# Where the output matrix is staged, and where a final scaling stands: two changes in the order of a fused gMLP and HGRN2 layer

## The chip, the cores and the metric

The kernel runs on all 8 cores of one Trainium2 chip. Each core takes four of the 32 prompt sequences (2048 rows of 1024) and two of the 16 sample sequences (16 rows each); the cores share nothing. The metric is the device time of the slowest core in microseconds (us).

A core has five engines with queues of their own, each worked off in order: TensorE (PE, matrix products into eight PSUM banks), VectorE (DVE), ScalarE (ACT), GpSimd (POOL) and SyncE (SP, which here issues nearly all DMAs). They are tied together by semaphores alone, which the program writes out by hand.

## What is computed

The reference, cut to one layer and one batch row:

```python
shift, scale, gate = split(silu(c) @ w_ada + b_ada, 3)
h = rmsnorm(x, norm_g) * (1 + scale) + shift
u, v, ga, q, f, i, gb = split(h @ w_in)          # 7 parts of 512 columns
v = layernorm(v)                                  # per row, over 512
a_out = u * (masked_w_sp @ v + b_sp) * silu(ga)   # chunks of 128 rows, 4 groups
o = hgrn2(silu(q), f, i, S0)                      # 4 heads, state 128 x 128, blocks
b_out = rmsnorm(o, gnorm_g) * silu(gb)            # per head
x = x + gate * (concat(a_out, b_out) @ w_out)     # gate: 1024 numbers per sequence
y = rmsnorm(x, g_final) * (1 + scale_f) + shift_f
```

The kernel folds `gate` into the output matrix: WOG = w_out * gate, 1024 x 1024 in bfloat16, made once for each sequence from w_out in float32.

## The kernel before, in words

The rows of a core are worked in groups of 512; four groups make one sequence, 16 the four prompt sequences, and group 16 is the sample rows. The main loop runs over iterations `it` (lines 786 to 1484 hold the order for each engine). Iteration `it` does three groups at once: g = it (input product, activations, spatial gate), p = it - 1 (state recurrence, attention, output product, residual) and q = it - 2 (final norm and store), and it also prepares group g + 1 (square sums, XM, H, and the transposes into HT).

**PE** (`pe_iter`) runs v (4 banks), f, q, gb, ga, u, i of group g, each 8 products of 128 x 512 columns a bank; between them stand the state products ds, att, sp, o, ms of group p, and at the end the output products (out) of group p from MIXA, MIXB and WOG. Banks are taken in turn (`take`, line 289): a product that wants a bank waits until its last reader is done. So the third f product (f2) waits for VH of the first v bank, gb1 and gb3 for state steps (ST), u and the ms products for the u and sp steps of VectorE.

**VectorE** (`dve_iter`, line 1183) runs, in this order: the statistics of the four v banks (`dve_bn`, lines 1030 and 1031), NB (1039), then eight state steps ST (1106, four instructions each), the final scaling `dve_fin` of group q (1065), XM (1013) and H (1021) of group g + 1, the attention masks (1076), the u and sp steps (1114, 1126), scans (1143), the o normalisation (KT 1152, MIXB 1153), and the residual (1173). **GpSimd** (`pool_iter`) has RST (1370, 1373), then LNV and RSV (1359, 1363, from the statistics, needed by NB), then SBF (1400), the final addition Y (1381), LNS and RSTD (1349, 1352) of group g + 1, MIXA (1421), KI and QD (1432, 1434). **ScalarE** (`act_iter`) has the square sums (646, 661), the activations TH, VH (704), Q, SGB, SG, then Ln, squares and exponentials.

In iterations 5, 9 and 13 a new sequence's WOG is made, by eight products of VectorE (`dve_wout`, line 1055: WOG[k] = stage[k] * gate, 128 x 1024). In these the flag `late` holds. Before the change the w_out rows are staged in three slots of XU, where the rows of group g + 1 otherwise stand, and the gate in E. So in a late iteration the loads of group g + 1, its squares, RSTD, XM and H all stand later in the queues, behind the products. SP's order there is: KT transpose, three w_out loads, the gate, five more w_out loads (each behind the product that frees its slot), three XU loads, the stores y of group q, the X loads, the fourth XU load, the HT transposes. KT is needed by ds, HT by v of the next iteration.

The first sequence's WOG (iteration 1) is staged in X and the sample's in other tiles; the change leaves both as they are.

Of the kernel before, what the change touches and what calls it, by code (L numbers as in the profile page):

```python
# [57 lines left out]
def build():  # L58
# [197 lines left out]
    def wout_slot(sq, k):  # L256

        if sq == NSEQ:
            return [TH[:, :, 64:320], Q[:, :, 64:320], SG[:, :, 64:320], SHB[:].rearrange("p (a c) -> p a c", a=4)][k % 4]
        return X[:, k % 4, :] if sq == 0 else flat(XU[:, 2 * (k % 3):2 * (k % 3) + 2, :])  # L260

    def wout_ring(sq):
        return 4 if sq == 0 else 3 if sq < NSEQ else 4
# [14 lines left out]
    def gate_of(sq):  # L278
        return SHF[:] if sq == 0 else flat(E[:])
# [408 lines left out]
    def act_ga(act, g, cg):  # L688
# [32 lines left out]
    def act_ln(act, g, h):  # L721
# [4 lines left out]
        act.wait_ge(s_th.sem, s_th.at(g, h))  # L726
        if GR[g].smp:
# [58 lines left out]
    def act_iter(act, it):  # L786
# [3 lines left out]
        late = it % 4 == 1 and it > 1  # L790
        act_f(act, g, 0)
        act_vh(act, g)
        for h in (1, 2, 3):
            if not late:
                act_sq(act, g + 1, h - 1)
# [13 lines left out]
        if not late:  # L809
            act_sq(act, g + 1, 3)  # L810
        act_ga(act, g, 1)
        act_cast_f(act, it, 11)
        if late:
            act_sq(act, g + 1, 0)
            act_sq(act, g + 1, 1)
        act_ga(act, g, 2)
        act_ga(act, g, 3)
        if late:
            act_sq(act, g + 1, 2)
# [22 lines left out]
        if late:  # L842
            act_sq(act, g + 1, 3)
# [287 lines left out]
    def dve_scan(dve, g, h):  # L1131
# [51 lines left out]
    def dve_iter(dve, it):  # L1183
# [22 lines left out]
        if late:
            dve_st(dve, p, 4)
            dve_wout(dve, sq, 6)
            dve_st(dve, p, 5)
            dve_wout(dve, sq, 7)  # L1210
            dve_st(dve, p, 6)
            dve_st(dve, p, 7)
        else:
            dve_xm(dve, g + 1, 0)
            dve_st(dve, p, 4)
            dve_h(dve, g + 1, 0)
            dve_cast_f(dve, it, 2)
            dve_st(dve, p, 5)
            dve_xm(dve, g + 1, 1)
            dve_cast_w(dve, it, 3)  # L1220
            dve_st(dve, p, 6)
            dve_h(dve, g + 1, 1)
            dve_cast_f(dve, it, 4)
            dve_modr(dve, it, 0)
            dve_st(dve, p, 7)
# [38 lines left out]
        dve_xm(dve, g + 1, 2 if late else 3)  # L1264
        dve_h(dve, g + 1, 2 if late else 3)
# [178 lines left out]
    def pool_iter(pool, it):  # L1444
# [5 lines left out]
        late = it % 4 == 1 and it > 1  # L1450
# [428 lines left out]
```

## Time and profile before

| what | value |
|---|---|
| runs shown | 1349.67, 1356.44, 1515.72 us; median 1356.44 |
| profiled execution | 1353.29 us; span of the slowest core (6) 1351.7 us, of all cores 1339.2 to 1351.7 us |
| PE busy | 1181.5 us (87% of the span) |
| VectorE, ScalarE, GpSimd busy | 1000.9 us (74%), 734.9 us (54%), 766.3 us (57%) |
| DMA | 199.64 MB, mean 148 GB/s |
| chain that ended last | PE 39%, issue 17%, VectorE 16%, GpSimd 12%, DMA 11%, ScalarE 3% |

All numbers are of core 6. The page's busy shares are means over the prologue (about 260 us, in which the weights are loaded and cast), the iterations and the tail, which have different limits. To see what bounds the iterations one has to cut the span at their borders: the first v statistic of an iteration (line 1030) is such a border. The views below: busy time by stretch gives, for each stretch, its length, then busy us of each engine with its instructions, PE's granted clock (1.00 is 2.4 GHz), the DMA engines' busy share and GB/s. A timeline has start, length, engine, line, operation and what it writes from what, how many instructions were merged, and in brackets the idle time ahead of it with what ended that. The view by line has count, busy us and mean ns of one, then the idle time ahead of the group. A DMA row has KB each and the median us from issue to landing.

### The profile page before, as it was taken

The page shows a single profiled execution, that of the slowest core. Times are in us where ns is not written, and L with a number is a line of the kernel's source. Part 1 is how long each engine was busy: PE and PEld are TensorE (multiplying, and loading weights), DVE is VectorE, ACT ScalarE, POOL GpSimd, SP SyncE. Part 2 cuts the span into 40 slices and gives each one's busy share as a digit, 9 for nine tenths or more (in the row PEclk, how much of TensorE's full clock was granted, in tenths as well). Part 3 has the DMA queues.
Part 4 walks back from the last instruction along what each step waited for, and adds up shares of the span by engine and source line. Part 5 has one row for each costly group of instructions (what it writes and reads, how often), then busy time and mean ns, then how long its engine had stood idle before and what let it go on. Part 6 is the DMA issues. An engine that isn't in the chain of part 4 may idle for free.

```text
span 1351.7 us, 21490 instructions; the slowest of 8 cores (1339.2 to 1351.7 us)
## 1 busy us (share of the span) xinstructions
PE 1181.5 (87%) x6786; PEld 551.5 (41%) x6786; DVE 1000.9 (74%) x1460; ACT 734.9 (54%) x1261; POOL 766.3 (57%) x564
## 2 busy tenths in 40 slices
PE   2387876799999998999999988999999998999964
PEld 0133323344444444454545443444445443444431
DVE  1465547687888787887878779787878877876785
ACT  2135536356565736665666545465756465565663
POOL 0125513284748575675757475656667664746575
PEclk9989878899999999999999999899999999999977
DMA  9786584725352564345434563343525555333373
GB/s 279 247 238 198 157 256 123 211 87 117 141 135 84 138 214 145 90 147 119 141 94 148 130 220 89 88 145 97 170 63 172 164 172 140 136 72 125 81 205 131
DMA packets 161250, 199.64 MB, mean 148 GB/s; under 512 B 107306, under 2 KB 114474, under 8 KB 160116
## 3 DMA queue, kind: packets, MB, share of 16 engines
q1 hardware_dynamic: 160828, 197.16, 50.2%
q8 instruction: 59, 0.97, 0.3%
q10 hardware_dynamic: 312, 1.10, 0.3%
q14 instruction: 51, 0.42, 0.1%
HBM read 137.35 MB, written 35.45 MB: 128 GB/s over the span
## 4 chain that ended last, share of the span: by engine, by line
PE 39%; issue 17%; DVE 16%; POOL 12%; DMA 11%; ACT 3%; SPq 1%; POOLq 0%; DVEq 0%; ACTq 0%
PE bank L305 39%; POOL QD L1434 4%; POOL KI L1432 3%; DMA WOG<-w_ada 3%; DVE ST L1106 2%; DVE MIXB L1153 2%; DVE XU L1021 2%; DMA E<-modscr 2%; DMA X<-w_adaf 2%; DVE KT L1152 2%; DVE E L1143 1%; DVE XU L1013 1%; DMA XU<-xp 1%; DMA X<-w_in 1%; DVE WOG L1055 1%
## 5 line engine op out<-in xcount | busy, mean ns | idle before, releaser
L305 PE MATMUL bank<-HT,Win 128*128 128x512 bf16 (+1 forms) x2720 | 603.9, 374 | 41.6 <-ACT VH L704 17.2
L305 PEld LDWEIGHTS bank<-HT,Win 128*128 128x128 bf16 x2720 | 249.9, 99 | 328.3 <-issue 65.4
L305 PE MATMUL bank<-Win,HT 128*128 128x512 bf16 (+1 forms) x1048 | 242.5, 385 | 22.1 <-DMA HT<-XU 18.3
L1400 POOL TENSOR_TENSOR SBF<-ST,DEC 128x512 bf16<-128x512 f32 x124 | 200.5, 1621 | 67.2 <-DVE ST L1106 50.9
L1421 POOL TENSOR_TENSOR MIXA<-SG,KI 128x512 bf16<-128x512 f32 (+1 forms) x68 | 98.8, 1455 | 116.9 <-DVE KI L1126 116.9
L1381 POOL TENSOR_TENSOR X<-X,SHF 128x1024 f32<-128x1024 f32 x60 | 162.0, 2712 | 3.0 <-DVE X L1065 3.0
L1106 DVE SCALAR_TENSOR_TENSOR ST<-ST,DEC,bank 128x128 f32<-128x128 f32 x496 | 138.4, 338 | 33.5 <-PE bank L305 25.1
L305 PEld LDWEIGHTS bank<-Win,HT 128*128 128x128 bf16 (+1 forms) x1048 | 102.2, 99 | 140.7 <-issue 31.5
L305 PE MATMUL bank<-WOG,MIXA 128*128 128x512 bf16 x512 | 131.4, 395 | 30.6 <-DVE WOG L1055 16.8
L1432 POOL TENSOR_TENSOR KI<-TH,EI 128x512 bf16<-128x512 f32 x64 | 92.8, 1450 | 108.2 <-ACT EI L748 104.9
L1013 DVE SCALAR_TENSOR_TENSOR XU<-XU,RSTD,GB 128x1024 f32<-128x1024 f32 x64 | 117.9, 1843 | 11.8 <-DMA SHB<-modscr 6.9
L305 PE MATMUL bank<-WOG,MIXB 128*128 128x512 bf16 x512 | 126.2, 385 | 0.0
L1021 DVE TENSOR_TENSOR XU<-XU,SHB 128x1024 bf16<-128x1024 f32 x64 | 104.5, 1633 | 1.0
L1143 DVE TENSOR_TENSOR_SCAN E<-BM,EI 128x512 f32<-128x512 bf16 x64 | 94.2, 1473 | 12.8 <-ACT EI L733 12.8
L748 ACT ACTIVATE EI<-E 128x512 f32<-128x512 f32 (+1 forms) x68 | 41.2, 606 | 101.0 <-DVE E L1143 101.0
L1065 DVE SCALAR_TENSOR_TENSOR X<-X,RST,GF 128x1024 f32<-128x1024 f32 x60 | 87.7, 1463 | 9.0 <-POOL RST L1373 9.0
L1434 POOL TENSOR_TENSOR QD<-Q,E 128x512 bf16<-128x512 f32 x64 | 94.0, 1469 | 0.0
L686 ACT ACTIVATE SGB<-bank 128x512 bf16<-128x512 f32 (+1 forms) x68 | 38.9, 574 | 99.6 <-PE bank L305 99.6
L1173 DVE TENSOR_TENSOR X<-bank,X 128x512 f32<-128x512 f32 x120 | 75.8, 677 | 19.3 <-PE bank L305 19.3
L305 PEld LDWEIGHTS bank<-WOG,MIXA 128*128 128x128 bf16 x512 | 50.7, 101 | 96.3 <-issue 42.3
L1114 DVE TENSOR_TENSOR SG<-bank,SG 128x512 f32<-128x512 f32 (+1 forms) x68 | 44.4, 652 | 58.2 <-PE bank L305 57.2
L670 ACT ACTIVATE TH<-bank 128x512 f32<-128x512 f32 (+1 forms) x68 | 38.7, 583 | 89.6 <-PE bank L305 89.6
(158 smaller groups left out, 1523.9 us busy)
## 6 DMA issues: line engine op xcount, KB each, us to landing
XU<-xp SPq DMA_DIRECT2D x63, 512.0 KB, 6.0
X<-xp SPq DMA_DIRECT2D x60, 512.0 KB, 7.0
yp<-X SPq DMA_DIRECT2D x60, 512.0 KB, 3.6
XU<-w_out SPq DMA_DIRECT2D x24, 512.0 KB, 4.4
X<-w_ada SPq DMA_DIRECT2D x8, 1024.0 KB, 9.0
X<-w_adaf SPq DMA_DIRECT2D x8, 1024.0 KB, 7.5
X<-w_in SPq DMA_DIRECT2D x6, 1024.0 KB, 15.6
WOG<-w_in SPq DMA_DIRECT2D x5, 1024.0 KB, 15.3
```

The source lines that it names most:

```text
L305: return nc.tensor.matmul(out, lhsT, rhs, start=start, stop=True, skip_group_check=True)
L1013: nc.vector.scalar_tensor_tensor(v, v, RSTD[:TS, t:t + 1], two(GB[:TS, :]), ALU.mult, ALU.mult)._wait_ge(s_rstd.sem, s_rstd.at(g, t // 3)) ...
L1021: nc.vector.tensor_tensor(two(hx(t)[:TS]), xu(g, t)[:TS], two(SHB[:TS, :]), ALU.add)._wait_ge(s_xm.sem, s_xm.at(g, t)).then_inc(s_h.sem, 1)
L1065: nc.vector.scalar_tensor_tensor(xr(q, t), xr(q, t), RST2[:TS, t:t + 1], GFS if GR[q].smp else two(GF[:]), ALU.mult, ALU.mult)._wait_ge(s_ ...
L1106: i = nc.vector.scalar_tensor_tensor(ST[n % 2][:, h, :], S[:, h, :], dec[:, h:h + 1], b[:, h, :], ALU.mult, ALU.add)
L1143: nc.vector.tensor_tensor_scan(ev(E, g, h)[:, 0:T], (BMS if c.smp else BM)[:, 0:T], ev(EI, g, h)[:, 0:T], 0.0, ALU.mult, ALU.add)._wait_ge ...
L1173: nc.vector.tensor_tensor(xh, b[:TS, 0:512], xh, ALU.add)._wait_ge(s_out.sem, s_out.at(p, i)).then_inc(s_xr.sem, 1)
L1381: nc.gpsimd.tensor_tensor(xr(q, t), xr(q, t), SHFS if GR[q].smp else two(SHF[:]), ALU.add)._wait_ge(s_fin.sem, s_fin.at(q, t)).then_inc(s_ ...
L1400: nc.gpsimd.tensor_tensor(SBF[:, n, :, :], S[:], dec.unsqueeze(2).broadcast_to([128, 4, 128]), ALU.mult).then_inc(s_sbf.sem, 1)
L1421: nc.gpsimd.tensor_tensor(MIXA[:, g % 2, cg, 0:T], SG[:, cg, 0:T], SPb[:, cg % 2, GR[g].so:GR[g].so + T], ALU.mult)._wait_ge(s_spb.sem, s_ ...
L1432: nc.gpsimd.tensor_tensor(kiv(g)[:, h, 0:T], TH[:, h, 0:T], ev(EI, g, h)[:, 0:T], ALU.mult)._wait_ge(s_ei.sem, s_ei.at(g, h)).then_inc(s_k ...
L1434: nc.gpsimd.tensor_tensor(qdv(g)[:, h, 0:T], Q[:, h, 0:T], ev(E, g, h)[:, 0:T], ALU.mult)._wait_ge(s_ee.sem, s_ee.at(g, h)).then_inc(s_qd. ...
```

## The change

The w_out rows of the second to fourth sequence are staged in two halves of SG, in EI and in E (a ring of four); the gate stands in MIXB, read as 1024 float32 numbers. So XU stays free, and every special order under `late` is dropped: square sums, RSTD, XM, H and XU loads of group g + 1 stand where they stand in ordinary iterations. The products are spread over VectorE's queue. The first two w_out loads and the gate are issued at the end of iteration 4, 8 and 12: the loads when MIXA is done, the gate when the out products are. ScalarE's writes into SG and EI and VectorE's first scan wait for the products that read these tiles.

In every iteration, `dve_fin(q, 0)` now stands behind the fourth statistic (before: between the third and the fourth), H of the third tile behind the third attention mask (before: ahead of it) and `dve_fin(q, 3)` behind the fourth mask (before: ahead of it).

```diff
-        return X[:, k % 4, :] if sq == 0 else flat(XU[:, 2 * (k % 3):2 * (k % 3) + 2, :])
+        return X[:, k % 4, :] if sq == 0 else flat((SG[:, 0:2, :], SG[:, 2:4, :], EI[:], E[:])[k % 4])
...
     def gate_of(sq):
-        return SHF[:] if sq == 0 else flat(E[:])
+        return SHF[:] if sq == 0 else flat(MIXB[:]).bitcast(F32)
...  act_ga
+        if g > 1 and g % 4 == 1 and cg % 2 == 0:
+            act.wait_ge(s_wog.sem, 8 * (g // 4) + 5 + cg // 2)
...  act_ln
+        if g > 1 and g % 4 == 1 and h == 0:
+            act.wait_ge(s_wog.sem, 8 * (g // 4) + 7)
...  dve_scan
+        if g > 1 and g % 4 == 1 and h == 0:
+            dve.wait_ge(s_wog.sem, 8 * (g // 4) + 8)
...  dve_iter
         for t in range(4):
-            if t == 3:
-                dve_fin(dve, q, 0)
+            if t >= 2:
+                dve_wout(dve, sq, t - 2)
             dve_bn(dve, g, t)
+        dve_fin(dve, q, 0)
         dve_nb(dve, g)
         dve_cast_w(dve, it, 2)
-        late = sq >= 0
-        if late:
-            dve_wout(dve, sq, 0)
-            dve_wout(dve, sq, 1)
         for n in range(4):
             dve_st(dve, p, n)
             if n == 1:
                 dve_fin(dve, q, 1)
+                dve_wout(dve, sq, 2)
             if n == 3:
+                dve_wout(dve, sq, 3)
                 dve_fin(dve, q, 2)
-            if late:
-                dve_wout(dve, sq, 2 + n)
...
+        dve_xm(dve, g + 1, 0)
+        dve_st(dve, p, 4)
+        dve_wout(dve, sq, 4)
+        dve_h(dve, g + 1, 0)
...
+        dve_xm(dve, g + 1, 1)
...
+        dve_st(dve, p, 6)
+        dve_wout(dve, sq, 5)
+        dve_h(dve, g + 1, 1)
...
         dve_att(dve, p, 0)
-        if not late:
-            dve_xm(dve, g + 1, 2)
+        dve_xm(dve, g + 1, 2)
         dve_att(dve, p, 1)
-        if not late:
-            dve_h(dve, g + 1, 2)
+        dve_wout(dve, sq, 6)
         dve_att(dve, p, 2)
-        dve_fin(dve, q, 3)
+        dve_h(dve, g + 1, 2)
         dve_att(dve, p, 3)
+        dve_fin(dve, q, 3)
+        dve_wout(dve, sq, 7)
...  sp_gate
-            sp.wait_ge(s_qd.sem, s_qd.done(4 * sq))
-            sp.wait_ge(s_dec.sem, s_dec.done(4 * sq))
+            sp.wait_ge(s_out.sem, s_out.done(4 * sq - 1))
...  sp_wout
-            sp.wait_ge(d_ht[k].sem, d_ht[k].done(4 * sq + 1))
             if k == 0:
-                sp.wait_ge(d_ht[3].sem, d_ht[3].done(4 * sq + 1))
+                sp.wait_ge(s_mixa.sem, s_mixa.done(4 * sq))
+            if k == 2:
+                sp.wait_ge(s_ki.sem, s_ki.done(4 * sq))
+            if k == 3:
+                sp.wait_ge(s_qd.sem, s_qd.done(4 * sq))
+                sp.wait_ge(s_dec.sem, s_dec.done(4 * sq))
...  sp_program
             sp_kt(sp, p)
             if g % 4 == 3:
                 sp_gb(sp, g // 4 + 1)
+            if sq:
+                sp_wout(sp, sq, 2)
+            for t in range(3):
+                sp_xn(sp, g + 1, t)
+                if sq and t < 2:
+                    sp_wout(sp, sq, 3 + t)
+            if sq:
+                for k in range(5, 8):
+                    sp_wout(sp, sq, k)
+            sp_xn(sp, g + 1, 3)
             for t in range(4):
                 sp_y(sp, q, t)
             sp_x(sp, p)
...
+            if it % 4 == 0:
+                sp_wout(sp, it // 4, 0)
+                sp_wout(sp, it // 4, 1)
             sp_ht(sp, g + 1)
+            if it % 4 == 0:
+                sp_gate(sp, it // 4)
```

The lines that left with `late` in ScalarE's, VectorE's, GpSimd's and SP's orders (square sums, XM, H, RSTD, loads at their late places) are not all shown.

## Rows read from the trace of the kernel before

**Rows 1.** Busy time by stretch: iteration 4; late iterations with the one behind.

```profile
400.06:469.58 69.52, 68.60 (x405) 32.76 (x404) 56.84 (x86) 43.23 (x75) 47.22 (x33) 1.00 0.43 118
469.58:621.40 151.82, 141.13 (x809) 66.13 (x808) 122.10 (x176) 86.49 (x149) 94.65 (x64) 0.98 0.48 143
760.45:917.24 156.79, 144.18 (x809) 67.05 (x808) 122.42 (x175) 86.70 (x149) 94.23 (x64) 0.96 0.47 138
1056.29:1205.67 149.38, 139.31 (x809) 65.59 (x808) 122.11 (x176) 86.32 (x149) 95.04 (x64) 0.99 0.48 145
```

**Rows 2.** Waits of PE, whole span: total us, times, longest us.

```profile
PE bank L305 <- ACT VH L704: 17.2, 11, 3.6
```

**Rows 3.** Timeline of PE, iterations 4, 5 and 10: start, length, [idle before, releaser].

```profile
409.79 3.61 PE L305 MATMUL bank<-HT,Win 128*128 128x512 bf16 x16 [0.81 <-ACT VH L704]
...
478.10 0.40 PE L305 MATMUL bank<-IB,KT 64*128 64x128 bf16 x8
...
495.40 3.51 PE L305 MATMUL bank<-HT,Win 128*128 128x512 bf16 x8 [2.81 <-DVE ST L1106]
...
532.90 4.39 PE L305 MATMUL bank<-WOG,MIXA 128*128 128x512 bf16 x12 [3.62 <-DVE KT L1152]
...
854.50 6.57 PE L305 MATMUL bank<-HT,Win 128*128 128x512 bf16 x16 [2.97 <-ACT VH L704]
```

**Rows 4.** Timeline of VectorE, iteration 4: statistics, final scaling, NB, last residual step.

```profile
401.78 0.70 DVE L1030 BATCH_NORM_STATS2 STATS<-bank 128x6 f32<-128x512 f32 x1 [0.81 <-PE bank L305]
...
403.51 0.70 DVE L1030 BATCH_NORM_STATS2 STATS<-bank 128x6 f32<-128x512 f32 x1 [0.81 <-PE bank L305]
...
404.34 1.26 DVE L1065 SCALAR_TENSOR_TENSOR X<-X,RST,GF 128x1024 f32<-128x1024 f32 x1
405.53 0.69 DVE L1030 BATCH_NORM_STATS2 STATS<-bank 128x6 f32<-128x512 f32 x1
...
407.84 0.99 DVE L1039 SCALAR_TENSOR_TENSOR NB<-MV,RSV 128x4 f32<-128x4 f32 x1 [1.40 <-POOL RSV L1363]
...
467.85 0.69 DVE L1173 TENSOR_TENSOR X<-bank,X 128x512 f32<-128x512 f32 x1 [0.93 <-PE bank L305]
```

**Rows 5.** Timeline of GpSimd in iteration 4, between statistics and NB.

```profile
406.52 0.19 POOL L1359 TENSOR_SCALAR LNV<-MV 128x4 f32<-128x4 f32 x1 [3.18 <-DVE MV L1031]
406.80 1.01 POOL L1363 TENSOR_TENSOR RSV<-LNV,NHALF 128x4 f32<-128x4 f32 x1
```

**Rows 6.** Timeline of VectorE in iteration 3, third final scaling.

```profile
345.89 1.28 DVE L1065 SCALAR_TENSOR_TENSOR X<-X,RST,GF 128x1024 f32<-128x1024 f32 x1
```

**Rows 7.** Timeline of GpSimd in iteration 3, beside it.

```profile
346.27 0.95 POOL L1349 TENSOR_SCALAR LNS<-SS 128x3 f32<-128x3 f32 x1 [0.63 <-ACT JUNK L646]
```

**Rows 8.** Timeline of VectorE in late iteration 5.

```profile
477.36 0.17 DVE L1039 SCALAR_TENSOR_TENSOR NB<-MV,RSV 128x4 f32<-128x4 f32 x1 [1.41 <-POOL RSV L1363]
```

**Rows 9.** DMA issues in short stretches from 480, 762, 467, 453 us.

```profile
XU<-w_out SPq DMA_DIRECT2D x1, 512.0 KB, 3.7
...
E<-modscr SPq DMA_DIRECT2D x1, 512.0 KB, 9.1
...
KT<-KI SPq DMA_TRANSPOSE x1, 4.3
...
HT<-XU SPq DMA_TRANSPOSE x4, 3.7
```

**Rows 10.** Timeline of SP's issues at the start of iteration 5.

```profile
467.25 1.79 SPq L1607 DMA_TRANSPOSE KT<-KI  x1
```

**Rows 11.** VectorE by line, 409 to 438 and 438 to 450 us.

```profile
L1106 DVE SCALAR_TENSOR_TENSOR ST<-ST,DEC,bank 128x128 f32<-128x128 f32 x32 | 9.0, 338 | 1.9 <-PE bank L305 1.3 <-DVE ST L1106 0.5
...
L1114 DVE TENSOR_TENSOR SG<-bank,SG 128x512 f32<-128x512 f32 x4 | 2.7, 682 | 2.6 <-PE bank L305 2.6
```

**Rows 12.** VectorE by line in late iteration 5, 479 to 505 us.

```profile
L1055 DVE TENSOR_TENSOR WOG<-XU,E 128x1024 bf16<-128x1024 f32 x8 | 10.5, 1320 | 1.8 <-DMA E<-modscr 1.8
```

**Rows 13.** Timeline of ScalarE in iteration 4, fourth square sum.

```profile
432.87 1.06 ACT L646 ACTIVATE XU<-XU 128x1024 bf16<-128x1024 f32 x1 [1.10 <-DVE XU L1021]
```

More of the change, by code:

```diff
@@ L259, in wout_slot @@
             return [TH[:, :, 64:320], Q[:, :, 64:320], SG[:, :, 64:320], SHB[:].rearrange("p (a c) -> p a c", a=4)][k % 4]
-        return X[:, k % 4, :] if sq == 0 else flat(XU[:, 2 * (k % 3):2 * (k % 3) + 2, :])
+        return X[:, k % 4, :] if sq == 0 else flat((SG[:, 0:2, :], SG[:, 2:4, :], EI[:], E[:])[k % 4])
     def wout_ring(sq):
-        return 4 if sq == 0 else 3 if sq < NSEQ else 4
+        return 4
     wout_order = [k % wout_ring(sq) for sq in range(NSEQ + 1) for k in range(8)]
@@ L1200, in dve_iter @@
                 dve_fin(dve, q, 1)
+                dve_wout(dve, sq, 2)
             if n == 3:
+                dve_wout(dve, sq, 3)
                 dve_fin(dve, q, 2)
-            if late:
-                dve_wout(dve, sq, 2 + n)
         dve_cast_f(dve, it, 0)
[L1206 to L1225, printed above, removed]
+        dve_xm(dve, g + 1, 0)
+        dve_st(dve, p, 4)
+        dve_wout(dve, sq, 4)
+        dve_h(dve, g + 1, 0)
+        dve_cast_f(dve, it, 2)
+        dve_st(dve, p, 5)
+        dve_xm(dve, g + 1, 1)
+        dve_cast_w(dve, it, 3)
+        dve_st(dve, p, 6)
+        dve_wout(dve, sq, 5)
+        dve_h(dve, g + 1, 1)
+        dve_cast_f(dve, it, 4)
+        dve_modr(dve, it, 0)
+        dve_st(dve, p, 7)
         dve_att(dve, p, 0)
-        if not late:
-            dve_xm(dve, g + 1, 2)
+        dve_xm(dve, g + 1, 2)
         dve_cast_f(dve, it, 6)
         dve_att(dve, p, 1)
-        if not late:
-            dve_h(dve, g + 1, 2)
+        dve_wout(dve, sq, 6)
         dve_att(dve, p, 2)
-        dve_fin(dve, q, 3)
+        dve_h(dve, g + 1, 2)
         dve_cast_f(dve, it, 8)
@@ L1263, in dve_iter @@
             dve_wout(dve, 0 if it == 1 else -1, k)
-        dve_xm(dve, g + 1, 2 if late else 3)
-        dve_h(dve, g + 1, 2 if late else 3)
+        dve_xm(dve, g + 1, 3)
+        dve_h(dve, g + 1, 3)
         dve_scan(dve, g, 2)
@@ L1457, in pool_iter @@
         pool_y(pool, q, 0)
-        if not late:
-            pool_rstd(pool, g + 1, 0)
+        pool_rstd(pool, g + 1, 0)
         pool_cast_w(pool, it, 3)
@@ L1466, in pool_iter @@
         pool_y(pool, q, 2)
-        if not late:
-            pool_rstd(pool, g + 1, 1)
+        pool_rstd(pool, g + 1, 1)
         pool_y(pool, q, 3)
         pool_cast_w(pool, it, 5)
-        if late:
-            pool_rstd(pool, g + 1, 0)
         pool_mixa(pool, g, 0)
@@ L1479, in pool_iter @@
         pool_kq(pool, g, 1)
-        if late:
-            pool_rstd(pool, g + 1, 1)
         pool_kq(pool, g, 2)
@@ L1732, in sp_program @@
             g, p, q = it, it - 1, it - 2
-            late = it % 4 == 1
+            sq = it // 4 if it % 4 == 1 else 0
             sp_kt(sp, p)
@@ L1736, in sp_program @@
                 sp_gb(sp, g // 4 + 1)
-            if late:
-                for k in range(3):
-                    sp_wout(sp, g // 4, k)
-                sp_gate(sp, g // 4)
-                for k in range(3, 8):
-                    sp_wout(sp, g // 4, k)
-                for t in (2, 0, 1):
-                    sp.wait_ge(s_wog.sem, 8 * (g // 4) + (7, 8, 6)[t])
-                    sp_xn(sp, g + 1, t)
-            else:
-                for t in range(4):
-                    sp_xn(sp, g + 1, t)
+            if sq:
[8 more added lines that the diff above has]
+            sp_xn(sp, g + 1, 3)
             for t in range(4):
@@ L1751, in sp_program @@
             sp_x(sp, p)
-            if late:
-                sp_xn(sp, g + 1, 3)
             if q % 4 == 3:
```

19 lines of the change are left out of this document (2 added, 17 removed).

## The prediction

> **What bounds the kernel now.** I read the lengths of the iterations first. An ordinary iteration takes 69.52 us from one first v statistic to the next, with TensorE (PE) busy for 68.60 us of it at full clock. The three iterations that rescale the output matrix (5, 9 and 13, "late" in the code) and the one behind each take 151.82, 156.79 and 149.38 us a pair, where two ordinary ones take 139.04 [rows 1]. So the excess of the three pairs is 12.78 + 17.75 + 10.34 = 40.87 us. This is all that the change could win there. An ordinary iteration is PE from end to end, with one small hole: the third f product of iteration g needs the bank that the v activation (VH) empties, and PE stands 0.81 us for it. That wait occurs 11 times [rows 2], in each of the iterations 2, 3, 4, 6, 7, 8, 10, 11, 12, 14 and 15, and never in a late one. Second, PE's own timeline says what the late iterations lose [rows 3]: 2.81 us for a state bank (VectorE's ST steps are late, products stand between them), then 3.62 us for the third head's normalisation (KT, line 1152, behind the two XU scalings that were pushed there). Behind each of these PE also runs at half speed for a while: 8 matmuls took 3.51 us. Third, VectorE's and GpSimd's timelines [rows 4 to 8] say what is next in line.
>
> **First final scaling behind the fourth v statistic.** It touches every iteration from 2 on. Today the scaling (line 1065, 1.26 us) stands between the third and fourth statistics, so the fourth starts at 405.53 [rows 4]; with the scaling gone it starts one step of 1.73 us behind the third (401.78 to 403.51, hence 405.24), a gain of 0.29 us. The scaling then starts 0.83 us after it (as 404.34 after 403.51), at 406.07, and ends at 407.33. Today GpSimd takes up LNV 0.99 us after that statistic starts, needs 0.19 us, then RSV for 1.01 us, and VectorE's NB follows at 407.84 [rows 4, 5]. In the new order LNV becomes ready at 406.23, in the middle of the scaling. What happens there is shown elsewhere in this trace: the same kind of GpSimd step, LNS, came to 346.27 with this very scaling running since 345.89, and took 0.95 us where LNV takes 0.19, until 0.05 us after the scaling's end [rows 6, 7]. So LNV ends at 407.38, RSV runs (0.09 behind it, as today) from 407.47 to 408.48, and NB starts 0.03 later at 408.51: 0.67 us later than today. VH and PE's hole follow it: 0.81 becomes 1.48 us. Eleven iterations cost 11 x 0.67 = 7.4 us. Bounds: without the hold the scaling would run beside LNV and RSV, and each iteration would gain 0.29 us (-3.2 us in all).
>
> The Trainium skill, page "SBUF — State Buffer", section "SBUF: two separate sides", says that VectorE, with two SBUF inputs, and GpSimd, reading SBUF, share a port pair under an exclusive lock, and whichever starts first keeps it for its whole instruction. By that rule this part costs 7.4 us, by free overlap it gains 3.2 us; the trace agrees with the rule, 0.95 against 0.19 us.
>
> **Staging in SG, EI, E and the gate in MIXB.** Two w_out loads are issued on SP ahead of the four HT transposes of iteration 4 (8, 12). These take 3.7 us to land [rows 9], and PE has the 64 out products to do (64 x 0.216 = 14 us) between the last i product, which lets them start, and the first v product, which needs them; two loads more at the front of the queue cost some 4 us at most. I put nothing; if that cover were gone, v would wait. The gate is now issued when the out products end (the last residual step takes up the last of them at 467.85 [rows 4], so about 467.9), and stands ahead of the KT transpose, which moves from 467.25 [rows 10] to about 469.1 and takes 4.3 us [rows 9]; the state products need it at 478.10 [rows 3], so this is hidden by 4 us. A load standing alone took 3.7 us, a gate behind three loads 9.1 us [rows 9]. The first product can start behind the second statistic, 2.55 us into the iteration (1.72 + 0.83) and so at 472.1, and the gate may take 4.2 us. It stands alone at the head of the queue, so I take 3.7: no wait; 9.1 would be 4.9 us late, with the third and fourth statistics, NB, VH and PE queued behind it. The other loads go out between the XU loads at the start of the iteration. SP waits for the first four products among them, so the fourth XU load, the y stores and the X loads queue behind the fourth product; in an ordinary iteration the fourth XU load waits for the second XU addition anyway, which is later still. ScalarE's new waits (first and third gate activations, first Ln) ask for the fifth to seventh products, which by the places below are done before. GpSimd's two RSTD steps return to their ordinary places. Nothing for any of these; what they lose by being held is in the upper bound below.
>
> **What the late iteration still costs.** The six moved XU steps (three scalings, three additions) come back between the ST steps, so the 2.81 and 3.62 us waits lose their cause, and the half clock with them. But VectorE gets eight products on top of an ordinary iteration. The first two stand ahead of the third and fourth statistics: the first starts 2.55 us in, each moves the statistic behind it by 1.13 to 1.2 us, and the fourth statistic starts at 5.65, the scaling at 6.5; by the chain above NB ends at 9.1. In an ordinary one it ends at 8.8 (407.84 + 0.99 - 400.06): +0.3 us. (A memset stands where the next GpSimd product is otherwise, so NB is 0.17 and not 0.99 us [rows 4, 8].) The six others stand between there and the first u step. The eight took 10.5 us today, 1.32 each [rows 12], so 7.9 us. Against this VectorE's idle time in the stretch is 1.9 us [rows 11], of which some 1.1 waits for state products that come no earlier, and 2.6 us ahead of the four u steps [rows 11]; the copy that starts a sequence saves 0.4. The last sp step, whose bank PE wants at once, is then 0.3 + 7.9 - 0.8 - 2.6 - 0.4 = 4.4 us late. ScalarE has a second chain: the fourth square waits for the third XU addition (idle 1.10, [rows 13]) and stands ahead of three gate activations, Ln and the o squares. That addition has five products and one attention mask (0.6 us) ahead of it: 0.3 + 6.6 + 0.6 - 0.8 - 0.4 = 6.3 us. Between 4.4 and 6.3 I take 5.5 us for each late iteration. Lower bound: products of 1.13 us with all 4.5 us of idle time used, 0.3 + 6.8 - 4.5 - 0.4 = 2.2 us. Upper: each of the six products holds a GpSimd step, or is held, for the 0.76 us that LNS lost [rows 7], 4.4 + 4.6 = 9 us.
>
> **The sum.** The profiled run took 1353.3 us (span 1351.7 us and 1.6 around it). 1353.3 - 40.9 + 7.4 + 3 x 5.5 = 1336 us. That is 1.3% under the profiled run and 1.5% under the median of the runs shown, 1356.4. Something like 2% is what a measurement of this kernel can tell from no change.
>
> **Rivals.** *The products vanish in VectorE's idle time*, and the late iteration is 1 us over an ordinary one: 13.5 us less, 1322.5 us. For it: VectorE is busy 56.84 of 69.52 us [rows 1]. Against it: the idle time stands elsewhere, behind the sp steps, not in the stretch. 17%. *The change does not cost what LNV's hold says*: GpSimd slips in ahead of the scaling, and every iteration gains 0.29 us: 1336 - 7.4 - 3.2 = 1325 us. Against it: the scaling is ready 0.16 us ahead of LNV. 14%. *The gate lands late* (slower than before): the new order puts the product that waits for it ahead of two statistics. At 9.1 us, as at iteration 9 today, PE stands 4.8 us longer at the f product, and at such a hole the clock can fall: 16 matmuls then took 6.57 us, 3.61 at full clock would be 3 us less [rows 3]. Three times 4.8 + 3, on top of the forecast, is 1359 us. It decides from a landing 4.2 us after issue on. For it: the 9.1 us; against: that one was queued behind KT and three loads. 9%.
>
> **How the numbers follow.** The forecast has 60%; its own range, from its bounds, is 1327 to 1347 us. To hold 8 in 10 the range takes in the two faster rivals and a part of the slower: 1320 to 1352. Faster by over 2% (under some 1328 us): most of the first rival (15), half of the second (8), a tenth of the forecast (6), together about 0.30. Slower by over 2% is past 1380, which only a gate later than any shown, or a clock that falls at the 1.48 us holes, would reach: 0.04. Within 2%: 0.66.
>
> **What would show it.** In an ordinary iteration LNV near 1.1 us in place of 0.19, PE's VH wait 1.4 to 1.5 in place of 0.81 us, and a length near 70.2. If LNV stays at 0.19 the second step is wrong. In the late ones: no 3.62 us wait for KT; a length of 74 to 77 us; PE waits for ST, SG, KI or the o squares (JUNK) of together 4 to 6 us; the idle time ahead of the first product near zero, or else the gate is late. The iteration behind like an ordinary one. The forecast is wrong if the late iterations come out under 72 or over 79 us.

## The result: 0.5% faster, not 1.5%

| | before | after |
|---|---|---|
| median of 20 runs each | 1355.93 us | 1347.88 us |
| ratio, 95% interval | | 0.9948 [0.9927, 0.9968] |
| profiled execution; span of the slowest core | 1353.29; 1351.7 us (core 6) | 1339.92; 1338.3 us (core 0) |
| spans of the eight cores | 1339.2 to 1351.7 us | 1330.1 to 1338.3 us |
| PE, VectorE busy on that core | 1181.5, 1000.9 us | 1175.9, 995.0 us |
| first statistic of iteration 2 to the end of iteration 15, mean over cores | 1013.1 us | 1003.7 us |
| iterations 5, 9, 13, mean over cores | 79.55, 80.98, 78.62 us | 76.45, 76.46, 76.44 us |
| the iterations behind them, mean over cores | 72.36, 72.17, 72.10 us | 70.19, 70.19, 70.20 us |

The kernel is 7 us faster by the ratio, 8 by the medians, where 20 were forecast; that is below the 2% that the verdict goes by. The medians are over all 20 runs, the ratio over those in which no half of the cores ran at a lower clock. The last three rows are worked out from the first v statistic of each iteration on all eight cores. These leave out the prologue, which the change hardly touches and which is not the same length in two executions (before 257.6 us on average over the cores, after 254.8). In this stretch the change is worth 9.4 us.

Here are the stretches of the kernel after on core 6: iteration 4, late iteration 5 with its follower, and the last one, 15. The columns are those of [rows 1].

```profile
397.11:467.30 70.19, 68.59 (x405) 32.76 (x404) 56.23 (x85) 43.23 (x75) 48.40 (x33) 1.00 0.44 130
467.30:543.47 76.17, 69.40 (x405) 32.67 (x404) 67.67 (x91) 43.02 (x75) 48.88 (x32) 1.00 0.57 168
543.47:613.66 70.19, 68.59 (x405) 32.78 (x404) 55.71 (x85) 43.12 (x75) 45.68 (x32) 1.00 0.39 113
...
1187.24:1260.13 72.89, 70.40 (x406) 33.12 (x405) 47.20 (x79) 38.72 (x66) 42.00 (x31) 0.98 0.26 82
```

An ordinary iteration went from 69.52 to 70.19 us, on every core; the late pair from 151.82 to 146.36 us. In the late iteration VectorE is busy for 11.4 us more than in the ordinary one (67.67 against 56.23), and PE is busy for hardly more: it stands.

What PE waited for on the same core, over the whole span (us, times, longest), answers [rows 2]:

```profile
PE bank L305 <- ACT VH L706: 21.0, 14, 2.4
...
PE bank L305 <- DVE KT L1148: 8.4, 4, 2.6
...
PE bank L305 <- ACT JUNK L770: 6.6, 4, 1.8
```

The VH wait now comes in all 14 iterations, the late ones too. KT's went from 19.6 us in 8 waits, the longest 3.6, to 8.4 in 4: the 3.62 us waits of the late iterations are gone, and a wait for the o squares (JUNK) has come.

Iteration 4, VectorE and then GpSimd (start, length, [idle before, releaser]), against [rows 4, 5]:

```profile
403.12 1.26 DVE L1059 SCALAR_TENSOR_TENSOR X<-X,RST,GF 128x1024 f32<-128x1024 f32 x1
405.56 0.99 DVE L1033 SCALAR_TENSOR_TENSOR NB<-MV,RSV 128x4 f32<-128x4 f32 x1 [1.18 <-POOL RSV L1343]
```

```profile
403.29 1.14 POOL L1339 TENSOR_SCALAR LNV<-MV 128x4 f32<-128x4 f32 x1 [2.90 <-DVE MV L1025]
```

LNV starts 0.17 us behind the scaling and ends 0.05 us behind the scaling's end (404.43 against 404.38): 1.14 us where it took 0.19. PE's hole answers it:

```profile
407.51 3.61 PE L305 MATMUL bank<-HT,Win 128*128 128x512 bf16 x16 [1.48 <-ACT VH L706]
```

And these are all of PE's holes in late iteration 5 on core 6, against [rows 3]:

```profile
477.45 3.61 PE L305 MATMUL bank<-HT,Win 128*128 128x512 bf16 x16 [1.22 <-ACT VH L706]
...
494.62 0.38 PE L305 MATMUL bank<-QD,KI 128*128 128x128 bf16 x4 [1.66 <-DVE ST L1100]
...
500.16 0.38 PE L305 MATMUL bank<-QD,KI 128*128 128x128 bf16 x4 [1.48 <-DVE ST L1100]
...
515.81 0.86 PE L305 MATMUL bank<-JUNK,ONESM 128*128 128x512 bf16 x2 [1.60 <-ACT JUNK L770]
...
523.41 0.38 PE L305 MATMUL bank<-JUNK,ONESM 128*128 128x512 bf16 x1 [0.42 <-DVE SG L1108]
...
524.06 0.38 PE L305 MATMUL bank<-JUNK,ONESM 128*128 128x512 bf16 x1 [0.28 <-DVE KI L1120]
```

They add up to 6.66 us. Each also costs some 0.16 us of PE's busy time (69.40 against 68.59 us, with five holes more): a 512-column matmul that stands alone takes 0.38 us in these rows, each one of 16 in a row 0.22. With the 0.97 us that the old ordinary iteration spends on its one hole, 6.66 + 0.96 - 0.97 = 6.65, the length over 69.52.

### The profile page after: what moved, and what is told of

The parts are those of the page before. It is cut to its first block, busy times and chain, and to the rows that moved or that the text cites. A ratio compares the mean times of both kernels' runs of the same rounds, so it can differ in the third digit from the quotient of the medians.

```text
span 1338.3 us, 21487 instructions; the slowest of 8 cores (1330.1 to 1338.3 us)
## 1 busy us (share of the span) xinstructions
PE 1175.9 (88%) x6786; PEld 549.4 (41%) x6786; DVE 995.0 (74%) x1460; ACT 734.1 (55%) x1261; POOL 770.6 (58%) x564
## 4 chain that ended last, share of the span: by engine, by line
PE 37%; issue 21%; DVE 15%; POOL 14%; DMA 8%; ACT 3%; SPq 0%; POOLq 0%; DVEq 0%; ACTq 0%
PE bank L305 37%; POOL QD L1414 5%; POOL KI L1412 4%; DMA WOG<-w_ada 2%; DMA X<-w_adaf 2%; DVE ST L1100 2%; DVE MIXB L1149 2%; DVE E L1139 2%; DVE KT L1148 1%; POOL MIXA L1401 1%; DVE XU L1015 1%; POOL RST L1353 1%; DVE WOG L1049 1%; DVE XU L1007 1%; POOL RSV L1343 1%
## 5 line engine op out<-in xcount | busy, mean ns | idle before, releaser
L1380 POOL TENSOR_TENSOR SBF<-ST,DEC 128x512 bf16<-128x512 f32 x124 | 205.4, 1661 | 56.2 <-DVE ST L1100 52.9
L1361 POOL TENSOR_TENSOR X<-X,SHF 128x1024 f32<-128x1024 f32 x60 | 158.7, 2654 | 4.1 <-DVE X L1059 4.1
L1412 POOL TENSOR_TENSOR KI<-TH,EI 128x512 bf16<-128x512 f32 x64 | 89.1, 1392 | 108.8 <-ACT EI L752 105.5
L305 PE MATMUL bank<-WOG,MIXA 128*128 128x512 bf16 x512 | 128.6, 390 | 17.0 <-DVE WOG L1049 14.4
L1007 DVE SCALAR_TENSOR_TENSOR XU<-XU,RSTD,GB 128x1024 f32<-128x1024 f32 x64 | 120.7, 1886 | 7.7 <-DMA SHB<-modscr 5.9
L1169 DVE TENSOR_TENSOR X<-bank,X 128x512 f32<-128x512 f32 x120 | 76.1, 677 | 23.6 <-PE bank L305 23.6
L1015 DVE TENSOR_TENSOR XU<-XU,SHB 128x1024 bf16<-128x1024 f32 x64 | 92.3, 1443 | 0.7
L1414 POOL TENSOR_TENSOR QD<-Q,E 128x512 bf16<-128x512 f32 x64 | 88.1, 1377 | 0.0
L1024 DVE BATCH_NORM_STATS2 STATS<-bank 128x6 f32<-128x512 f32 (+1 forms) x65 | 45.3, 697 | 53.2 <-PE bank L305 53.1
```

The source lines that it names most:

```text
L305: return nc.tensor.matmul(out, lhsT, rhs, start=start, stop=True, skip_group_check=True)
L1007: nc.vector.scalar_tensor_tensor(v, v, RSTD[:TS, t:t + 1], two(GB[:TS, :]), ALU.mult, ALU.mult)._wait_ge(s_rstd.sem, s_rstd.at(g, t // 3)) ...
L1015: nc.vector.tensor_tensor(two(hx(t)[:TS]), xu(g, t)[:TS], two(SHB[:TS, :]), ALU.add)._wait_ge(s_xm.sem, s_xm.at(g, t)).then_inc(s_h.sem, 1)
L1169: nc.vector.tensor_tensor(xh, b[:TS, 0:512], xh, ALU.add)._wait_ge(s_out.sem, s_out.at(p, i)).then_inc(s_xr.sem, 1)
L1361: nc.gpsimd.tensor_tensor(xr(q, t), xr(q, t), SHFS if GR[q].smp else two(SHF[:]), ALU.add)._wait_ge(s_fin.sem, s_fin.at(q, t)).then_inc(s_ ...
L1380: nc.gpsimd.tensor_tensor(SBF[:, n, :, :], S[:], dec.unsqueeze(2).broadcast_to([128, 4, 128]), ALU.mult).then_inc(s_sbf.sem, 1)
```

## The experiments

Theory: the scaling behind the fourth statistic costs each ordinary iteration 0.67 us by holding LNV, and the late iterations cost what VectorE's eight products are late at the sp steps. Rivals: the scaling costs nothing, or the gate or ScalarE sets the late iterations. Ten kernels; the last two columns are lengths of iterations in the one traced execution of each, in us:

| kernel | median us | ratio to before, 95% | ordinary | late (gate in time) |
|---|---|---|---|---|
| after | 1347.88 | 0.9948 [0.9927, 0.9968] | 70.19 | 76.1 |
| e1: only the scaling moved | 1354.84 | 1.0007 [0.9978, 1.0037] | 70.19 | 79 to 83 |
| e2: after, scaling back | 1339.34 | 0.9879 [0.9857, 0.9902] | 69.52 | 76.4 |
| e3: after, scaling behind NB | 1344.72 | 0.9918 [0.9894, 0.9943] | 70.47 (69.70 in 4, 8, 12) | 76.3 |
| e4: six products cut | 1331.50, one profiled run | | 70.19 | 69.9 |
| f1: after, square later | 1342.90, one run | | 70.19 | 75.6 |
| f2: e2, SBF ahead of RST | 1336.42 | 0.9877 [0.9857, 0.9896] | 69.90 (69.12 in 4, 8, 12) | 76.4 |
| f3: products behind NB | 1343.44, one run | | 70.19 | 77.9 |
| f4: f2 and f1 | 1336.02 | 0.9875 [0.9853, 0.9897] | 69.90 (69.12 in 4, 8, 12) | 75.8 |
| g1: no wait for the gate | 1339.23, one run | | 70.19 | 76.1 |
| g2: e2 and f1 | 1335.44 | 0.9886 [0.9866, 0.9906] | 69.52 | 75.9 |

### The scaling alone, on the kernel before

```diff
         for t in range(4):
-            if t == 3:
-                dve_fin(dve, q, 0)
             dve_bn(dve, g, t)
+        dve_fin(dve, q, 0)
         dve_nb(dve, g)
```

> The kernel before, with the first final scaling alone moved behind the fourth v statistic. Theory (GpSimd's LNV is held until the scaling ends): ordinary iterations 70.19 us in place of 69.52, PE's hole at the third f product 1.48 in place of 0.81 us, LNV 1.15 in place of 0.19 us; iteration 15 longer by 0.7 to 2.4 us; in all 8 to 10 us slower than before (ratio 1.006 to 1.008). Rival (the 0.67 us come from the other moves: the third XU addition and the last scaling behind their masks, or SP's new order): ordinary iterations stay at 69.52 us, ratio 0.999 to 1.001.

Ordinary iterations took 70.19 us with a hole of 1.48, as said, and yet the time did not move. The iterations behind the late ones gave back what the others lost. There RST comes late (in iteration 5 ScalarE's last exponentials waited 4.90 us for VectorE's scan, and the squares that RST needs stand behind them); in the kernel before, the first scaling waited for RST and the fourth statistic waited behind the scaling. VectorE and PE of the kernel before, iteration 6:

```profile
556.15 1.28 DVE L1065 SCALAR_TENSOR_TENSOR X<-X,RST,GF 128x1024 f32<-128x1024 f32 x1 [2.37 <-POOL RST L1373]
557.35 0.69 DVE L1030 BATCH_NORM_STATS2 STATS<-bank 128x6 f32<-128x512 f32 x1
```

```profile
561.61 3.61 PE L305 MATMUL bank<-HT,Win 128*128 128x512 bf16 x16 [3.27 <-ACT VH L704]
```

And the same place in this kernel, where the statistic no longer stands behind it:

```profile
562.63 3.61 PE L305 MATMUL bank<-HT,Win 128*128 128x512 bf16 x15 [1.48 <-ACT VH L704]
```

These three iterations went from 72.36, 72.17 and 72.10 us to 70.40, 69.73 and 70.40 (means over cores), 6.1 us in all. About half of it is the earlier statistic: the third f product starts 9.98 us into these iterations on average, where it started at 10.93. The other half is TensorE's clock: the 16 matmuls behind that hole took 4.02 us on average where they had taken 5.10. In the kernel before they took more than the 3.6 us of the full clock in 21 of the 24 cases (three iterations, eight cores), here in 6; iteration 6 on core 6 is one of the few that kept it in both. The ordinary ones and iteration 15 lost 5.7, the late ones 0.25 in all; the stretch from iteration 2 to the end of 15 is 1012.9 us, 0.2 less than before. This credit is real in the kernel before. In the full change it is not to be had a second time: there the iterations behind are ordinary ones, by the staging alone.

### The scaling put back, in the kernel after

```diff
             if t >= 2:
                 dve_wout(dve, sq, t - 2)
+            if t == 3:
+                dve_fin(dve, q, 0)
             dve_bn(dve, g, t)
-        dve_fin(dve, q, 0)
         dve_nb(dve, g)
```

> The changed kernel, with the first final scaling put back between the third and fourth v statistics; all else as changed. Theory: ordinary iterations 69.52 us again, iteration 15 about 70.5; late iterations 75 to 76 us; 8 to 10 us faster than the changed kernel, ratio to before 0.986 to 0.990. Rival (other moves cost it): ordinary iterations stay at 70.19 us and the ratio at 0.995.

```profile
401.36:470.89 69.53, 68.18 (x397) 32.73 (x404) 56.23 (x86) 43.27 (x75) 47.20 (x33) 1.00 0.45 132
```

```profile
407.83 0.19 POOL L1340 TENSOR_SCALAR LNV<-MV 128x4 f32<-128x4 f32 x1 [3.16 <-DVE MV L1025]
```

This is iteration 4 on core 6, columns as above, and its LNV. The ordinary iteration is back at 69.5 us, its hole at 0.81 and LNV at 0.19; the late one stays (76.36 us). From iteration 2 to the end of 15 it takes 997.3 us, 6.5 less than after. So the change is two things: staging and spreading win some 16 us (ratio 0.988), and the moved scaling takes about 6.5 of them. The two other moves (H of the third tile, the last scaling) are among the 16; no run parts them from the staging.

### The scaling behind NB

```diff
             dve_bn(dve, g, t)
-        dve_fin(dve, q, 0)
         dve_nb(dve, g)
+        dve_fin(dve, q, 0)
```

> The changed kernel, with the first final scaling one step later still, behind NB. Theory (the hold): LNV and RSV run beside nothing, NB starts 0.96 us earlier than in the changed kernel, PE's hole is 0.52 us, ordinary iterations 69.23 us, 11 x 0.96 = 10.6 us less and late ones 0.5 to 1.2 us less: ratio to before 0.983 to 0.988. Rival (the scaling is in the way of the state steps wherever it stands): the hole moves to the state banks, and ordinary iterations stay at 69.5 to 70.2 us.

PE's holes in iteration 6 (core 6):

```profile
554.42 3.61 PE L305 MATMUL bank<-HT,Win 128*128 128x512 bf16 x15 [0.53 <-ACT VH L706]
...
595.38 0.38 PE L305 MATMUL bank<-JUNK,ONESM 128*128 128x512 bf16 x1 [0.79 <-DVE SG L1108]
596.04 0.38 PE L305 MATMUL bank<-JUNK,ONESM 128*128 128x512 bf16 x1 [0.28 <-DVE KI L1120]
```

LNV runs free and the hole falls to 0.53 us. But PE now waits at the end of the state products for VectorE's u and sp steps. This is the stretch of the iteration:

```profile
544.97:615.44 70.47, 68.33 (x397) 32.77 (x404) 58.76 (x85) 43.47 (x75) 45.22 (x32) 1.00 0.39 114
```

VectorE is busy for 58.76 us where it was 55.7 to 56.2. Its sum of work is not what makes the u steps late, as it still waits 1.14 us for PE's bank ahead of the first u step. Behind that, its two scans take 2.21 and 1.91 us where they took 1.21 and 1.22 in the same iteration of the kernel after. The first scan and GpSimd's MIXA beside it, here and then in the kernel after:

```profile
584.71 2.21 DVE L1139 TENSOR_TENSOR_SCAN E<-BM,EI 128x512 f32<-128x512 bf16 x1 [0.64 <-ACT EI L737]
584.55 1.29 POOL L1401 TENSOR_TENSOR MIXA<-SG,KI 128x512 bf16<-128x512 f32 x1
```

```profile
583.44 1.21 DVE L1139 TENSOR_TENSOR_SCAN E<-BM,EI 128x512 f32<-128x512 bf16 x1
583.60 2.13 POOL L1401 TENSOR_TENSOR MIXA<-SG,KI 128x512 bf16<-128x512 f32 x1 [1.07 <-DVE KI L1120]
```

The scan, earlier now, meets ScalarE's Ln, waits 0.64 us for it and comes 0.16 us behind MIXA, where it came 0.16 us ahead: now the scan is held. What is won at the f product is lost at the u steps. The rival was right that the gain comes back, but the hole moved to the u steps and not to the state banks, and most ordinary iterations are longer than its 70.2 us. In time this kernel and the kernel after cannot be told apart: their intervals overlap.

### Six products cut short

```diff
+            n = 8 if 0 < sq and k > 1 else D
-            nc.vector.tensor_tensor(WOG[:, k, :], wout_slot(sq, k), gate_of(sq), ALU.mult)...
+            nc.vector.tensor_tensor(WOG[:, k, 0:n], wout_slot(sq, k)[:, 0:n], gate_of(sq)[:, 0:n], ALU.mult)...
```

> The changed kernel, with the third to eighth product of each late iteration cut to 8 of 1024 columns; the rest of the new matrix is left out. Theory (VectorE's product time is what the late iteration still costs, through the state banks, and through the fourth square sum that holds ScalarE): late iterations fall from 76.1 to about 70 us, the holes for ST and JUNK go, the hole at the third f product (1.2 us and more where the gate is late) stays. Rival (the gate and the two products between the statistics cost it): late iterations stay over 73 us.

```profile
462.42:532.36 69.94, 68.17 (x397) 32.74 (x404) 58.65 (x91) 43.02 (x75) 45.44 (x32) 1.00 0.61 184
742.93:816.82 73.89, 69.87 (x397) 33.12 (x404) 61.22 (x91) 43.12 (x75) 44.10 (x32) 0.98 0.60 174
```

Where the gate was in time (iteration 5, first row) the late iteration is an ordinary one: the ST and JUNK holes are gone and only this one is left in PE's row:

```profile
472.57 3.61 PE L305 MATMUL bank<-HT,Win 128*128 128x512 bf16 x15 [1.23 <-ACT VH L706]
```

VectorE is busy for 9.0 us less (58.65 against 67.67), and 6.2 of these come out at PE, 1.04 for each product; the rest turns into waits of VectorE for PE. The second row (iteration 9) is a late gate, for which the first product waits 1.63 us: with VectorE no longer behind, it shows in full.

### ScalarE's square later

```diff
-        act_sq(act, g + 1, 3)
+        if not late:
+            act_sq(act, g + 1, 3)
         act_ga(act, g, 1)
...
         act_osq(act, p, 1)
+        if late:
+            act_sq(act, g + 1, 3)
```

(GpSimd's RSTD step for it likewise, behind the third MIXA.)

> The changed kernel, in late iterations with the fourth square sum of ScalarE behind the first two o squares and GpSimd's second RSTD behind the third MIXA, so that nothing of ScalarE's queue waits for the third XU addition ahead of Ln. Theory (ScalarE's queue, held 5.4 us by that addition, makes the 1.6 us hole for JUNK): the JUNK hole goes and late iterations fall from 76.1 to about 74.5 us. Rival (VectorE's sum of work sets the end, and the JUNK hole only stands where its last u and sp steps would make PE wait anyway): the hole turns into one for SG or KI, late iterations stay at 75.5 to 76.2 us.

The same place of late iteration 5, core 6:

```profile
511.92 1.89 PE L305 MATMUL bank<-HT,Win 128*128 128x512 bf16 x8 [0.51 <-DVE SG L1112]
519.65 0.38 PE L305 MATMUL bank<-JUNK,ONESM 128*128 128x512 bf16 x1 [1.09 <-DVE SG L1112]
```

The JUNK hole of 1.60 us is gone, and VectorE's u steps are late instead, as the rival said: 75.64 us, 0.5 less. From NB to the last sp step VectorE waits here for neither ScalarE nor a bank of PE, and for GpSimd once, 0.8 us (RSTD). So its own queue, with what GpSimd holds in it, makes the late iteration 75.64 - 69.52 = 6.1 us longer, and ScalarE's chain adds half a microsecond. It does so through VectorE, whose first scan waits 0.73 us for ScalarE's Ln in the kernel after and not here.

### The first SBF ahead of RST

```diff
         pool_cast_w(pool, it, 1)
+        pool_sbf(pool, p, 0)
         pool_rst2(pool, q)
...
-        for n in range(3):
+        for n in range(1, 3):
             pool_sbf(pool, p, n)
```

> The changed kernel with the first final scaling back between the third and fourth statistics, and with GpSimd's first SBF product ahead of RST, so that it no longer runs beside NB. Theory (an ordinary iteration's NB takes 0.99 us in place of 0.17 because GpSimd's SBF got there first): NB 0.17 us, PE's hole at the third f product goes from 0.81 to 0, ordinary iterations 68.7 us, 8 to 9 us less than with the scaling back alone, ratio to before 0.981 to 0.984. Rival (VectorE's work up to the last sp step is as long as PE's, so that every gain at the f product comes back as a hole at ms): ordinary iterations stay at 69.3 to 69.6 us, ratio 0.987 to 0.989.

NB took 0.16 us, and the f hole is gone (0.35 us in iteration 6 alone), but iteration 3 on core 6 again shows the two holes at the other end, 0.79 and 0.28 us. Ordinary iterations took 69.90 us, longer than e2's 69.52, those in 4, 8 and 12 took 69.12, and iteration 15 took 68.8 instead of 70.5. In time the two kernels cannot be told apart. It is e3's lesson a second time: VectorE still waits 1.16 us for PE's bank ahead of the first u step, so the rival had the hole and the ratio right and the reason wrong. The first scan waits 0.61 us for Ln, starts 0.14 us behind MIXA and takes 2.21 us.

### The first two products behind NB

```diff
-            if t >= 2:
-                dve_wout(dve, sq, t - 2)
             dve_bn(dve, g, t)
         dve_fin(dve, q, 0)
         dve_nb(dve, g)
+        dve_wout(dve, sq, 0)
+        dve_wout(dve, sq, 1)
```

> The changed kernel with the first two products of a late iteration behind NB in place of ahead of the third and fourth statistics. Theory (a late gate stretches the late iteration on some cores through the statistics; VectorE's sum of work does the rest): all cores have late iterations of one length, 76 to 78 us, since the 1.6 us of idle time between the statistics is no longer used and the gate no longer matters; the hole at the third f product is 0.6 us or less, those for ST and ms are larger. Rival (the products ahead of the statistics are what the late iteration still costs): late iterations fall below 75 us.

Late iterations took 77.9 to 78.0 us on all cores, 1.8 more, so between the statistics these two products do use time in which VectorE would stand. The gate no longer tells the cores apart. PE's holes add up to the same 6.7 us; the rest is half rate behind the second ST hole, as the second row shows (8 matmuls take 1.89 us at full clock; here the granted clock is 0.54 from 496.05 to 499.80 us, and 1.00 behind it):

```profile
496.05 0.52 PE L305 MATMUL bank<-QD,KI 128*128 128x128 bf16 x4 [2.37 <-DVE ST L1100]
496.36 3.48 PE L305 MATMUL bank<-HT,Win 128*128 128x512 bf16 x8
```

That the clock itself cost 1.7 us is not to be concluded. VectorE waits for no bank of PE in this stretch, so the end is its own, and slow matmuls fill time in which PE would stand.

### Both together, and without SBF

> Both: the scaling back between the statistics, SBF ahead of RST, and the square sum later in late iterations. Theory: ordinary iterations 68.7 us and late ones 74 to 75 us, ratio to before 0.977 to 0.981. Rival (VectorE's sum of work bounds both): ordinary 69.3 to 69.6, late 75.5 to 76.5 us, ratio 0.986 to 0.989.

> The changed kernel with the first final scaling back between the third and fourth statistics and the fourth square sum later in late iterations. Theory (ordinary iterations are set by the hole behind NB, late ones by VectorE's sum of work with ScalarE's square just behind): ordinary 69.52 us, late 75.7 to 76 us where the gate is in time, 1.5 to 2 us less in all than with the scaling back alone; ratio to before 0.985 to 0.988. Rival (the square only shifts the hole): late 76.4 us as with the scaling back alone, ratio 0.988.

These join the edits above. Late iterations took 75.8 and 75.9 us where the gate was in time, up to 78.7 where not. Their ratios, like e2's and f2's, lie between 0.9875 and 0.9886, with intervals that overlap nearly whole. The best that these runs show is some 1.2% under the kernel before, and the simplest way there is e2.

### No wait for the gate

```diff
-        if k == 0 and sq < NSEQ:
+        if k == (2 if sq else 0) and sq < NSEQ:
             dve.wait_ge(d_gate.sem, 16 * (sq + 1))
...
+            gate = GB[:] if sq and k < 2 else gate_of(sq)
```

> The changed kernel, where the first two products of a late iteration multiply with another row that has long been loaded (GB) and do not wait for the gate; the third product waits for it. So a quarter of the new matrix has the wrong factor. Theory (a gate later than 4.2 us after its issue is the only reason that late iterations differ between cores): all cores have late iterations of 76.1 us, no idle time ahead of the first product; the mean falls by 0.3 to 0.4 us a late iteration, the slowest core's by up to 1.9. Rival (other transfers, of XU or of w_out, make them differ): some cores keep late iterations of 76.4 to 78 us.

All 24 late iterations took 76.0 to 76.1 us, though the gates landed 4.0 to 6.6 us after issue. So in the kernel after it is the gate that makes the cores differ. It costs there 76.45 - 76.06 = 0.4 us per late iteration on average, and most of it on one core. Core 0 of the kernel after, where the gate landed 5.7 us after issue, its first product and its f product:

```profile
470.25 1.23 DVE L1049 TENSOR_TENSOR WOG<-SG,MIXB 128x1024 bf16<-128x1024 f32 x1 [1.47 <-DMA MIXB<-modscr]
```

```profile
477.73 5.30 PE L305 MATMUL bank<-HT,Win 128*128 128x512 bf16 x16 [2.66 <-ACT VH L706]
```

There the product waits 1.47 us, the hole is 2.66 instead of 1.22, and the 16 matmuls behind it take 5.30 instead of 3.61 us (granted clock 0.68 in that stretch). Much of this is absorbed by the later ST waits: 77.90 us in place of 76.1.

## Why the prediction missed, by its steps

The signs that it named in the traces came, except on the one core with a late gate; the sum missed, as several of its terms were mis-sized. The measured 1347.9 us lies just beyond the slow edge of the forecast's own range, 1327 to 1347.

**Hold of LNV: right in mechanism and size.** Forecast 70.2 us, a hole of 1.48 and LNV near 1.1; measured 70.19, 1.48 and 1.14, and all of it gone in e2. The Trainium skill's page "SBUF — State Buffer", section "SBUF: two separate sides", has it that VectorE in a step with two SBUF inputs and GpSimd in one that reads SBUF take one port pair under an exclusive lock, and the first to start keeps it; LNV's end 0.05 us behind the scaling's agrees. One instance was mis-sized. Iteration 15 grew from 70.53 to 72.44 us on average over cores, not by 0.67: its hole went from 1.70 to 2.37 us, and on six of the eight cores the matmuls behind it then ran at half rate for a part (granted clock 0.68 on core 6, 1.00 on core 0). PE in iteration 15, core 6 and core 0:

```profile
1198.54 5.30 PE L305 MATMUL bank<-HT,Win 128*128 128x512 bf16 x16 [2.37 <-ACT VH L706]
```

```profile
1202.75 3.61 PE L305 MATMUL bank<-HT,Win 128*128 128x512 bf16 x16 [2.37 <-ACT VH L706]
```

That is 1.2 us of the miss.

**Staging and gate: mostly right.** The KT wait and the half rate behind it are gone, the iterations behind are ordinary (70.19), and the loads stop nothing. The gate was put at 3.7 us and no wait, with 4.2 us as the point from which it decides. On seven cores it landed 4.0 to 4.7 us after issue, at that edge, and on core 0 at 5.7 to 5.8 us. That is 3 x 0.4 = 1.2 us of the miss; the rival's 4.8 us of standing did not come.

**The late iteration: the step that failed.** "Between 4.4 and 6.3 I take 5.5"; 6.6 was measured where the gate was in time. The holes are those named, and ST, JUNK, SG and KI add up to 5.44 us, within the 4 to 6 said. The part at VH is 0.41 us over the ordinary hole, near the 0.3 said. The working broke at the VectorE chain, put at 4.4 us, the smaller of the two: in f1, where ScalarE's wait is gone, the late iteration is still 6.1 us longer. VectorE's waits from NB to the last sp step of late iteration 5, kernel after, core 6 (us, times, longest), say that it is the bound:

```profile
DVE NB L1033 <- POOL RSV L1343: 1.2, 1, 1.2
DVE XU L1007 <- POOL RSTD L1332: 0.8, 1, 0.8
DVE E L1139 <- ACT EI L737: 0.7, 1, 0.7
```

It waits for no bank of PE; in the same stretch of ordinary iteration 4 such waits are 3.2 (SG) and 1.4 us (ST). So the idle time was all used up, 4.6 us and more than the 3.4 that the prediction counted. Two things outweighed that. The waits for RSTD and Ln, 1.5 us, do not occur in that ordinary iteration. And the price of a product was too low. Of the eight products in late iteration 5 of the kernel after (core 6), six take 1.21 us and the two from EI take 2.06 and 2.76. These two, and what GpSimd is at when they start:

```profile
479.58 2.06 DVE L1049 TENSOR_TENSOR WOG<-EI,MIXB 128x1024 bf16<-128x1024 f32 x1
...
503.69 2.76 DVE L1049 TENSOR_TENSOR WOG<-EI,MIXB 128x1024 bf16<-128x1024 f32 x1
```

```profile
478.61 1.95 POOL L1380 TENSOR_TENSOR SBF<-ST,DEC 128x512 bf16<-128x512 f32 x1 [0.32 <-DVE ST L1100]
...
499.73 5.64 POOL L1361 TENSOR_TENSOR X<-X,SHF 128x1024 f32<-128x1024 f32 x2
```

They start in the middle of an SBF and of a Y step (two Y steps take the 5.64 us) and end some 1.1 us behind that step's end. The tile is not the cause: in f3 the first product from EI takes 1.22 us and the one from E behind it 1.98. The six behind NB take 9.7 us where 7.9 were put; the 1.32 us apiece of the kernel before was itself a mean over seven free products and one that was held, 2.06 us. By these rows the sum is 0.4 (NB) + 9.7 + 1.5 - 4.6 - 0.4 (the copy) = 6.6, as measured. That it closes so well is in part luck: it leaves out that, against iteration 4, the two scans and three XM steps are also longer there, by 1.4 and 1.2 us, and that three final scalings are shorter by 1.5, the copy saves 0.6 and the products overlap their neighbours by 0.5. The prediction had the hold as its upper bound, on all six products; it should have been in the sum, on some. The in-time part is 3 x (6.54 - 5.5) = 3.1 us of the miss, with 76.06 as the late iteration.

**The excess to be won: 2.2 us too large.** 40.87 us is core 6, the slowest core of the profiled run. The mean over the eight cores is 38.7.

So of the 17.0 us forecast (40.9 - 7.4 - 16.5) the misses are 3.1 + 1.2 + 1.2 + 2.2 = 7.7, which leaves 9.3; 9.4 was measured between iteration 2 and the end of 15. The remaining 3 of the 20 us by which the forecast lay under the median is that it started from a run of 1353.3 us. Some 1 us more, from the 9.4 there to the 8 by the medians, stays open. What the late gates cost in the other runs is not known, as one execution of a kernel was traced. It can be more: in the traces of e2 and f2, whose gate is issued at the same place, it landed 5 us or more after issue on two and on six cores, and late iterations there took up to 80.3 us. The time is that of the slowest core, so one such core is enough.

**The rivals.** The products do not vanish: in e4, where they nearly do, the late iteration is 70 us. The hold is real. The late gate occurred in part, on one core. What no rival had is what e1 shows: a step held back by RST was itself holding back a statistic, so in the kernel before the move that costs 0.67 us in an ordinary iteration wins 2 us in each of three, half of it by the clock.

## What to carry to other kernels

Before a two-input VectorE step is moved, look at which small GpSimd step on the critical path will become ready while it runs: 1.26 us of VectorE cost 0.67 us of PE in every iteration here. Add up an engine's whole work to its last deadline, with the waits and holds that the new order brings: in the late iteration these were what the 4.4 us left out. A gain at one place can change who goes first at the next: the f holes that e3 and f2 shortened came back at the u steps, as a scan that had started 0.16 us ahead of a GpSimd step now started behind it. And read an excess that is to be won on all cores, since the slowest core of one run holds that run's accidents.

## What the hardware showed unexpectedly

- The same 2.37 us hole at the same place of iteration 15 was followed by 16 matmuls in 5.1 to 5.3 us on six cores and in 3.61 us on two; on core 0 a hole of 3.08 us (iteration 9) was followed by 3.61 us, and one of 2.66 us (iteration 5) by 5.30. In the kernel before, 1.70 us at the place in iteration 15 was followed by 3.61 us on all eight cores.
- The gate, 512 KB at the head of the same queue, took from 4.0 to 5.8 us to land in the kernel after, up to 6.6 us in g1 and 7.3 us in f2, differing by core.
- The hold goes both ways and lengthens the large VectorE steps too: the same product took 1.21, 2.06 or 2.76 us beside different GpSimd steps. Which of the two gives way can differ at one and the same place: in iteration 13 of the kernel after, on core 6, the first product from EI took 1.22 us, and the SBF step beside it, 1.95 us in iteration 5, took 3.08, though by the rows SBF had started some 0.97 us earlier both times.
